# Zero fills moved from the SyncE queue to two large ScalarE transfers, and 32-row transposes for the sample tile

## The chip, the cores and the metric

The kernel runs on one core of a Trainium2 chip. The core has five engines: TensorE (PE, with its weight loads as PEld), VectorE (DVE), ScalarE (ACT), GpSimd (POOL) and SyncE (SP), which here only issues transfers. Sixteen DMA engines move data between device memory and on-chip memory. The metric is the device time in microseconds of one execution; less is better. The kernel before took 1564.55 us in the median of three executions (1564.07 to 1566.53).

## The reference

One step of a two-layer decoder over 256 prompt rows and 32 sample rows (8 requests of 4 tokens) of width 1024. Each layer adds a mixing sublayer and a channel sublayer:

```python
for l in range(DEPTH):                                     # DEPTH = 2
    # mixing: h = rmsnorm(x); p = h @ w_in, split into u, v, xb, q
    #   a = u * (W_s v + b)          gated, in chunks of 128
    #   b = multi-scale causal means of xb
    #   o = cross-attention of q into 256 memory rows
    x = x + concat(rmsnorm(a), rmsnorm(b), rmsnorm(o)) @ w_out
    # channel: h = rmsnorm(x)
    if l == 0: x = x + (silu(h @ wg) * (h @ wu)) @ wd        # dense, width 2816
    else:      x = x + sum over the 2 best of 8 experts of gate * swiglu_e(h)   # width 3584
y = rmsnorm(x)
```

Everything is float32. The outputs are the final rows of both groups and small caches of each layer.

## The kernel before, in words

**Precision.** Each float32 product is made of three matmuls (`mm3`, L307 to L311): high part by high part, high by low, low by high. ACT makes the high part of a weight chunk (`split_hi`, L293), DVE the low part (`split_lo`, L297).

**The stream.** All large weights are laid out as 402 chunks of 1 MB. SP loads them one after another into a ring of six buffers, `raw`; the load of chunk c waits until chunk c - 6, which had the same buffer, has its low part (`load_chunk`, L281 to L286). The high and low parts lie in rings of three. TensorE uses the chunks in order and counts them in `chunk_used`.

**The stages.** Layer 0: keys and values of the memory rows, mixing, then the dense channel sublayer with 22 chunks of gate and up weights (`C_UP` on) and 12 of down weights. Layer 1: mixing, then the router and the expert stage (336 chunks, from about 575 us to the end).

**The turns.** Before each of the large products the normalised rows `xn` (three tiles: 128, 128 and 32 rows) are transposed by TensorE, one block of 128 columns at a time (`turn`, L1280 to L1299, transposes at L1291), into one of two PSUM banks. ACT writes the high part of the block (`turn_hi`, L528), DVE the low part (`turn_lo`, L803), and TensorE then makes the block's share of the product. There are eight turns: two of the memory rows with tiles 0 and 1 alone, and per layer a mixing turn (product 6 matmuls a block), a merge turn (9 matmuls of 512 columns a block) and a channel turn (6 matmuls in layer 0; the router's 4 in layer 1), these six with all three tiles and 8 blocks each. On PE the transposes of block k stand ahead of the product of block k - 1.

**The third tile.** It has only 32 rows. The transposes before read all 128, so POOL clears `xn[:, 2, :]` at the start of each layer (L430, L438) and DVE waits for that (`xn_blank`) before it scales the 32 rows (L796).

**The slots.** The expert stage gathers and returns rows through two tables in device memory: `x_slots` (3072 rows of 4 KB) and `y_slots` (1024 rows). They are zeroed from one on-chip tile of zeros, 1 KB per descriptor. In the kernel before SP does this: behind each of 18 loads of up chunks it issues a fill of 160 rows of `x_slots`, and behind the last up chunk one of 192 rows and one of the last 128 rows of `y_slots` (L275; 3200 rows, 20 fills). POOL waits for all of them long after, before it scatters rows (L474).

**ACT at the start of the up stage.** Behind the channel turn's last `turn_hi` of layer 0 come, per chunk, the high part of the chunk two ahead and the silu of the chunk just made (L632 to L639). DVE makes the low part of the chunk two ahead and then the hidden rows of the chunk just made (L960 to L963). TensorE's chunk f waits for the low part of chunk f and for the hidden rows of chunk f - 2 (`H_out`).

## Time and profile before

| What | Value |
|---|---|
| three executions | 1566.53, 1564.07, 1564.55 us; median 1564.55 |
| the profiled one | 1566.53 us, of which its span is 1564.8 us |
| PE busy | 1478.5 us (94%) |
| DVE, ACT, POOL busy | 1164.8 us (74%), 956.1 us (61%), 81.8 us (5%) |
| mean granted clock of TensorE | 0.982 |
| chain that ended last | PE 86%, DVE 6%, ACT 4%, issue 2% |
| DMA moved | 456.83 MB, mean 292 GB/s |
| weight chunks | 402 of 1024 KB on SP's queue, median 7.0 us from issue to landing |
| first load of 512 KB, nothing ahead but 96 KB | 3.8 us to landing |
| fills of `x_slots` | 18 of 640 KB, 9.7 us; 1 of 768 KB, 8.7 us |
| fill of `y_slots` | 1 of 512 KB, 9.0 us |
| one high part (L293), one low part (L297) | mean 1915 ns, 2292 ns |

A time in the profile is in microseconds from the start of the span. "Busy" of PE comes from modelled ends of pipelined matmuls, so the starts of neighbouring instructions tell more than their lengths. The clock is what the throttle granted as a share of 2.4 GHz: 1.0 is 2.4 GHz, 0.5 is 1.2 GHz. In brackets behind an instruction stand the time for which its engine was idle before it and what ended that time. `SPq` and `ACTq` are the queues of SP and ACT, q1 and q10 in the DMA views.

### The profile page before, as it was taken

What the parts mean: (1) busy time and instruction counts of PE and PEld (TensorE: products, weight loads), DVE (VectorE), ACT (ScalarE), POOL (GpSimd) and SP (SyncE); (2) the same over time, 40 slices, a digit from 0 to 9 for tenths busy, and PEclk for the clock granted to TensorE, in tenths of its full rate; (3) what the DMA queues carried; (4) which work ended last, traced back from release to release, by engine and by line L of the source; (5) the groups of instructions that cost most, each with busy time, mean ns of one, the idle gap of its engine ahead of it and who ended that gap; (6) DMA issues with size and microseconds to landing.
All of it is one profiled execution on the core that took longest, in us unless ns stands there. A gap on an engine that the chain in (4) does not pass through costs nothing.

```text
span 1564.8 us, 21548 instructions
## 1 busy us (share of the span) xinstructions
PE 1478.5 (94%) x7632; PEld 1239.8 (79%) x7632; DVE 1164.8 (74%) x1058; ACT 956.1 (61%) x925; POOL 81.8 (5%) x107
## 2 busy tenths in 40 slices
PE   4899899999799869999999999999999999999996
PEld 3687699999788657888888888888888887888774
DVE  3635455544455368889898898889888889889997
ACT  4434354333344247777777777777777777777774
POOL 2001000000201030000000000000000000001011
PEclk9999999999899979999999999999999999999999
DMA  8445577542442239999999999999999999999992
GB/s 338 150 148 176 175 246 245 195 169 101 189 167 96 81 142 362 367 362 391 360 368 398 365 368 390 370 365 386 374 374 383 363 370 380 364 365 359 406 388 83
DMA packets 77097, 456.83 MB, mean 292 GB/s; under 512 B 7649, under 2 KB 20863, under 8 KB 25455
## 3 DMA queue, kind: packets, MB, share of 16 engines
q1 hardware_dynamic: 73086, 442.64, 75.4%
q10 hardware_dynamic: 2016, 7.34, 1.1%
q0 software_dynamic: 1952, 6.28, 1.0%
q8 instruction: 27, 0.44, 0.1%
q14 instruction: 16, 0.12, 0.0%
HBM read 434.63 MB, written 21.88 MB: 292 GB/s over the span
## 4 chain that ended last, share of the span: by engine, by line
PE 86%; DVE 6%; ACT 4%; issue 2%; POOL 1%; ACTq 0%; DMA 0%; DVEq 0%; POOLq 0%; SPq 0%
PE bank L309 28%; PE bank L311 27%; PE bank L310 27%; ACT whi L293 2%; DVE wlo L297 2%; PE bank L1644 2%; PE bank L1291 1%; ACT junk L519 1%; DVE hT_lo L803 1%; DVE x L1138 0%; DVE xn L796 0%; PE bank L1417 0%; ACT hT_hi L528 0%; POOL rstd L419 0%; PE bank L1622 0%
## 5 line engine op out<-in xcount | busy, mean ns | idle before, releaser
L297 DVE TENSOR_TENSOR wlo<-raw,whi 128x2048 fp32r<-128x2048 f32 x402 | 920.7, 2292 | 203.3 <-ACT whi L293 191.8
L293 ACT ACTIVATE whi<-raw 128x2048 fp32r<-128x2048 f32 x402 | 768.9, 1915 | 162.7 <-PE bank L311 162.3
L309 PE MATMUL bank<-whi,gT_hi 128*128 128x512 f32 x896 | 363.8, 406 | 1.8 <-DVE gT_lo L1143 1.8
L310 PE MATMUL bank<-wlo,gT_hi 128*128 128x512 f32 x896 | 353.3, 394 | 0.0
L311 PE MATMUL bank<-whi,gT_lo 128*128 128x512 f32 x896 | 352.7, 394 | 0.0
L311 PEld LDWEIGHTS bank<-whi,gT_lo 128*128 128x128 f32 x896 | 168.8, 188 | 39.6
L309 PEld LDWEIGHTS bank<-whi,gT_hi 128*128 128x128 f32 x896 | 168.7, 188 | 35.7 <-issue 2.0
L310 PEld LDWEIGHTS bank<-wlo,gT_hi 128*128 128x128 f32 x896 | 169.3, 189 | 34.1
L309 PE MATMUL bank<-whi,eT_hi 128*128 128x512 f32 x448 | 174.8, 390 | 1.9 <-DVE eT_lo L1158 1.9
L311 PE MATMUL bank<-whi,eT_lo 128*128 128x512 f32 x448 | 175.2, 391 | 0.0
L310 PE MATMUL bank<-wlo,eT_hi 128*128 128x512 f32 x448 | 174.6, 390 | 0.0
L309 PE MATMUL bank<-whi,hT_hi 128*128 128x512 f32 (+4 forms) x304 | 113.7, 374 | 14.4 <-DVE hT_lo L803 9.4
L309 PE MATMUL bank<-hT_hi,whi 128*128 128x288 f32 x384 | 117.1, 305 | 2.6 <-DVE hT_lo L803 2.3
L699 ACT ACTIVATE eT_hi<-bank 128x256 fp32r<-128x256 f32 x112 | 43.1, 385 | 123.7 <-PE bank L1644 123.7
L310 PE MATMUL bank<-hT_lo,whi 128*128 128x288 f32 x384 | 114.7, 299 | 0.0
L311 PE MATMUL bank<-hT_hi,wlo 128*128 128x288 f32 x384 | 114.7, 299 | 0.0
L310 PE MATMUL bank<-wlo,hT_hi 128*128 128x512 f32 (+4 forms) x304 | 110.1, 362 | 0.0
L311 PE MATMUL bank<-whi,hT_lo 128*128 128x512 f32 (+4 forms) x304 | 109.8, 361 | 0.0
L309 PEld LDWEIGHTS bank<-whi,eT_hi 128*128 128x128 f32 x448 | 84.1, 188 | 20.9 <-issue 1.5
L311 PEld LDWEIGHTS bank<-whi,eT_lo 128*128 128x128 f32 x448 | 84.1, 188 | 17.8
L310 PEld LDWEIGHTS bank<-wlo,eT_hi 128*128 128x128 f32 x448 | 84.1, 188 | 17.8
L528 ACT ACTIVATE hT_hi<-bank,const 128x288 fp32r<-128x288 f32 (+1 forms) x64 | 31.1, 493 | 84.7 <-PE bank L1291 83.9
(220 smaller groups left out, 1462.4 us busy)
## 6 DMA issues: line engine op xcount, KB each, us to landing
raw<-in_stream SPq DMA_DIRECT2D x402, 1024.0 KB, 7.0
x_slots<-zero SPq DMA_DIRECT2D x18, 640.0 KB, 9.7
rows_e<-x_slots ACTq DMA_DIRECT2D x7, 512.0 KB, 7.7
y_slots<-y_rows ACTq DMA_DIRECT2D x7, 512.0 KB, 8.6
table<-in_table SPq DMA_DIRECT2D x2, 896.0 KB, 14.4
const<-in_const SPq DMA_DIRECT2D x1, 1192.0 KB, 21.6
stage<-in_mem SPq DMA_DIRECT2D x2, 512.0 KB, 3.8
x<-in_x_prompt SPq DMA_DIRECT2D x1, 1024.0 KB, 10.8
```

Source lines behind the costliest of these rows:

```text
L293: nc.scalar.activation(whi[:, slot % SPL, :], raw[:, slot, :], ACT.Copy).then_inc(hi_ready, 1)
L297: nc.vector.tensor_tensor(wlo[:, slot % SPL, :], raw[:, slot, :], whi[:, slot % SPL, :].bitcast(F), ALU.subtract).then_inc(lo_ready, 1)
L309: nc.tensor.matmul(out, a_hi, b_hi, start=start, stop=False, **kw)
L310: nc.tensor.matmul(out, a_hi, b_lo, start=False, stop=False, **kw)
L311: return nc.tensor.matmul(out, a_lo, b_hi, start=False, stop=stop, **kw)
L519: last = nc.scalar.activation(junk[0:r, 0:src.shape[-1]], src[0:r, t, :], ACT.Square, accum_out=ss[0:r, n, t:t + 1])
L528: nc.scalar.activation(hT_hi[:, k, 0:n_tok], bank[k % 2][:, 0:n_tok], ACT.Copy, scale=gains[:, l, which, k:k + 1]).then_inc(turned_hi, 1)
L699: nc.scalar.activation(eT_hi[:, s % 2, :, :].rearrange("p a b -> p (a b)"), bank[4 + s % 2][:, 0:256], ACT.Copy).then_inc(S["eT_hi_out"], 1)
L803: V.scalar_tensor_tensor(out=hT_lo[:, k, 0:n_tok], in0=bank[k % 2][:, 0:n_tok], scalar=gains[:, l, which, k:k + 1], in1=hT_hi[:, k, 0:n_to ...
L1291: last = T.transpose(bank[k % 2][:, t * P:(t + 1) * P], xn[:, t, k * P:(k + 1) * P], ident)
L1644: last = T.transpose(bank[4 + s % 2][:, b * P:(b + 1) * P], eh[:, s % 2, b * P:(b + 1) * P], ident)
```

## The change

Three things are edited. The fills leave SP's queue; ACT issues two transfers instead, right behind the last `turn_hi` of layer 0's channel turn, one of all 3072 rows of `x_slots` and one of all 1024 rows of `y_slots`. The clearing of `xn[:, 2, :]` and the wait for it go. And the transposes in `turn` take as many rows as the tile has.

```diff
@@ block.sync
-            sp.wait_ge(S["zero_set"], 1)
             with nc.sync.Fori(0, UP_CH // RAWS) as i:
                 for j in range(RAWS):
                     c = C_UP + RAWS * i + j
                     load_chunk(sp, (c, c), (C_UP + j) % RAWS)
-                    fill(sp, x_slots[bass.ds((RAWS * i + j) * FILL, FILL), :], FILL)
...
-            fill(sp, x_slots[NE * SLOTS - FILL_LEFT:NE * SLOTS, :], FILL_LEFT)
-            fill(sp, y_slots[Y_ROWS:Y_ROWS + P, :], P)
@@ block.gpsimd
-            nc.gpsimd.memset(xn[:, 2, :], 0.0).then_inc(S["xn_blank"], 1)
...
                     pool.wait_ge(S["x_dense"], KD + 2)
-                    nc.gpsimd.memset(xn[:, 2, :], 0.0).then_inc(S["xn_blank"], 1)
                     zero_pair(qs)
...
-            pool.wait_ge(zero_filled, 16 * FILLS)
+            pool.wait_ge(zero_filled, 32)
@@ block.scalar
                 turn_hi(l, G_FFN, NT)
 
                 if l == 0:
+                    act.wait_ge(S["zero_set"], 1)
+                    blank = zero.rearrange("p (a d) -> p a d", a=1)
+                    nc.scalar.dma_start(x_slots.rearrange("(p a) (b d) -> p (a b) d", p=P, b=4),
+                                        blank.to_broadcast([P, NE * SLOTS // P * 4, D // 4])).then_inc(zero_filled, 16)
+                    nc.scalar.dma_start(y_slots.rearrange("(p a) (b d) -> p (a b) d", p=P, b=4),
+                                        blank.to_broadcast([P, 4 * NE, D // 4])).then_inc(zero_filled, 16)
                     act.sem_inc(y_saved, 16)
@@ block.vector
-                dve.wait_ge(S["xn_blank"], l + 1)
@@ block.tensor, turn
                     for t in tiles:
-                        last = T.transpose(bank[k % 2][:, t * P:(t + 1) * P], xn[:, t, k * P:(k + 1) * P], ident)
+                        r = ROWS[t]
+                        last = T.transpose(bank[k % 2][:, t * P:t * P + r], xn[0:r, t, k * P:(k + 1) * P],
+                                           ident[0:r, 0:r])
```

How the instructions stand. On PE, in the merge turn of layer 0, the transposes of one block and the head of the product, before (`L1291` is the transposes, `xn` their input, `L309` the first matmul of `mm3`):

```order
L1291 MATMUL bank<-const,xn 128x128 [waits turned_lo]
L1291 MATMUL bank<-const,xn 128x128 x2
L309 MATMUL bank<-whi,hT_hi 128x512 [waits turned_lo]
L310 MATMUL bank<-wlo,hT_hi 128x512
L311 MATMUL bank<-whi,hT_lo 128x512
```

and with the change, where the lines are numbered ten to nine lower (`L1281` is the transposes, `L299` the first matmul):

```order
L1281 MATMUL bank<-const,xn 128x128 [waits turned_lo]
L1281 MATMUL bank<-const,xn 128x128
L1281 MATMUL bank<-const,xn 128x32
L299 MATMUL bank<-whi,hT_hi 128x512 [waits turned_lo]
L300 MATMUL bank<-wlo,hT_hi 128x512
L301 MATMUL bank<-whi,hT_lo 128x512
```

Nothing changed its place; the third transpose of each block now takes 32 rows and writes 32 columns, in 48 blocks.

On ACT, from the end of layer 0's channel turn to the first silu of the up stage, before (`L528` is `turn_hi`, `L293` the high part of a chunk, `L638` the silu):

```order
L528 ACTIVATE hT_hi<-bank,const 128x288 [waits turned] x7
L632 UNCONDITIONAL_BRANCH
L632 ISA
L292 ISA [waits raw_full2]
L293 ACT_TABLE_LOAD
L293 ACTIVATE whi<-raw 128x2048 [waits chunk_used]
L637 REGISTER_ALU
L638 ACT_TABLE_LOAD
L638 ACTIVATE sg<-bank 128x288 [waits chunk_used]
```

and with the change (`L512`, `L283` and `L628` are the same three; `L617` and `L619` the new transfers, in descriptors of 256 elements):

```order
L512 ACTIVATE hT_hi<-bank,const 128x288 [waits turned] x7
L617 DMA x_slots<-zero 12288x1x256 [waits zero_set]
L619 DMA y_slots<-zero 4096x1x256
L622 UNCONDITIONAL_BRANCH
L622 ISA
L282 ISA [waits raw_full2]
L283 ACT_TABLE_LOAD
L283 ACTIVATE whi<-raw 128x2048 [waits chunk_used]
```

The two transfers stand ahead of the high part of the third up chunk (`C_UP + 2`) and of the silu of the first. On SP the loop over the up chunks holds only the loads now, and its 20 fills are gone.

## Rows read from the trace of the kernel before

**Rows 1.** Windows, up stage: busy us (instructions) PE, PEld, DVE, ACT, POOL; clock; DMA; GB/s.

```profile
200.00:220.00 20.00, 20.00 (x153) 20.00 (x152) 13.97 (x16) 10.33 (x10) 0.00 (x0) 1.00 0.83 284
```

**Rows 2.** Timeline, PE, layer 0's merge turn: start us, us, engine, line, op, names.

```profile
147.07 0.49 PE L1291 MATMUL bank<-const,xn 128*128 128x128 f32 x3
147.32 0.48 PE L309 MATMUL bank<-whi,hT_hi 128*128 128x512 f32 x1
```

**Rows 3.** Timeline, PE, expert stage, round the one 32-row transpose (L1629).

```profile
1423.87 0.56 PE L1629 MATMUL bank<-const,sel 128*128 128x128 f32 x3
1424.36 0.50 PE L309 MATMUL bank<-whi,gT_hi 128*128 128x512 f32 x1
```

**Rows 4.** Source line L1629, PE: ns min/median/max, first and last start, shapes.

```profile
L1629 PE MATMUL bank<-const,sel x3: 243/272/273, 1423.9 to 1424.2; 128*128 128x128 f32 x2, 32*128 32x32 f32 x1
```

**Rows 5.** Timeline, PE, layer 0's channel turn.

```profile
192.22 0.49 PE L1291 MATMUL bank<-const,xn 128*128 128x128 f32 x3
192.74 0.40 PE L309 MATMUL bank<-hT_hi,whi 128*128 128x288 f32 x1
```

**Rows 6.** Timeline, POOL, DVE and PE, start of layer 1's first turn.

```profile
412.46 0.95 POOL L438 MEMSET xn<- 128x1024 f32 x1
413.36 2.02 POOL L423 MEMSET qs_hi<- 128x2304 f32 x1
413.45 2.46 DVE L796 TENSOR_SCALAR xn<-x,rstd 32x1024 f32<-32x1024 f32 x1 [1.35 <-POOL xn L438]
...
416.06 1.51 PE L1291 MATMUL bank<-const,xn 128*128 128x128 f32 x6 [8.62 <-DVE xn L796]
...
421.83 0.84 PE L1291 MATMUL bank<-const,xn 128*128 128x128 f32 x3
```

**Rows 7.** Timeline, ACT, PE and DVE, where the up stage begins.

```profile
196.70 0.50 ACT L528 ACTIVATE hT_hi<-bank,const 128x288 fp32r<-128x288 f32 x1 [0.92 <-PE bank L1291]
...
198.52 1.92 ACT L293 ACTIVATE whi<-raw 128x2048 fp32r<-128x2048 f32 x1
...
198.72 0.29 PE L309 MATMUL bank<-hT_hi,whi 128*128 128x288 f32 x1
...
200.47 2.29 DVE L297 TENSOR_TENSOR wlo<-raw,whi 128x2048 fp32r<-128x2048 f32 x1 [2.71 <-ACT whi L293]
...
203.61 0.46 DVE L963 TENSOR_TENSOR HT_lo<-hf,HT_hi 128x288 f32 x1
```

**Rows 8.** Tile x_slots, issue instructions: ns min/median/max, first and last start.

```profile
L275 SPq DMA_DIRECT2D x_slots<-zero x19: 561/561/704, 126.4 to 280.4; - x19
...
L730 ACTq DMA_DIRECT2D rows_e<-x_slots x7: 356/360/3650, 599.6 to 1321.8; - x7
```

**Rows 9.** DMA view of 285.2 to 288.2 us, fill packets nearly alone.

```profile
DMA packets 962, 1.05 MB, mean 351 GB/s; under 512 B 24, under 2 KB 949, under 8 KB 949
```

**Rows 10.** Timeline, issues of SP and ACT at 828 us.

```profile
828.08 0.33 SPq L286 DMA_DIRECT2D raw<-in_stream  x1
...
829.00 0.36 ACTq L709 DMA_DIRECT2D y_slots<-y_rows  x1
```

**Rows 11.** DMA view, 829.4 to 833.0 us: queue, kind: packets, MB, share.

```profile
q1 hardware_dynamic: 160, 1.19, 96.8%
q10 hardware_dynamic: 1, 0.00, 0.3%
```

**Rows 12.** DMA view of 833.5 to 834.5 us.

```profile
q10 hardware_dynamic: 58, 0.24, 57.6%
q1 hardware_dynamic: 26, 0.17, 40.8%
```

**Rows 13.** Timeline, SP's issues round layer 0's channel turn.

```profile
177.27 0.34 SPq L286 DMA_DIRECT2D raw<-in_stream  x1
...
202.94 0.34 SPq L286 DMA_DIRECT2D raw<-in_stream  x1
```

**Rows 14.** Page, part 6: line, engine, op, count, KB each, us to landing.

```profile
stage<-in_mem SPq DMA_DIRECT2D x2, 512.0 KB, 3.8
```

More of the change, by code:

```diff
@@ L63 @@
 Y_ROWS = (NE - 1) * P
-FILL = NE * SLOTS // (UP_CH - UP_CH % RAWS) // 32 * 32
-FILL_LEFT = NE * SLOTS - FILL * (UP_CH - UP_CH % RAWS)
 SETTLES = 7
@@ L264, in build @@
             "y_hi_out", "y_out", "y_last_out", "scat_done", "x_added", "fin_out",
-            "to_row_out", "from_row_out", "got_added", "zero_set", "xn_blank", "ticked", "settled")}
+            "to_row_out", "from_row_out", "got_added", "zero_set", "ticked", "settled")}
         zero_filled, x_spread, rows_in, y_saved, got_in = (
@@ L270, in build @@
         block = ctx.enter_context(nc.Block())
-        def fill(eng, rows, n):
-            blank = zero.rearrange("p (a d) -> p a d", a=1)
-            eng.dma_start(rows.rearrange("r (b d) -> (r b) d", b=4).rearrange("(p a) d -> p a d", p=P),
-                          blank.to_broadcast([P, n // 32, D // 4])).then_inc(zero_filled, 16)
-        FILLS = UP_CH // RAWS * RAWS + 2
         def load_chunk(sp, c, slot):
```

## The prediction

> **What bounds the kernel now.** I read the page first: TensorE is busy 94% of the span and carries 86% of the chain that ended last, so what counts is every moment in which TensorE is late. Then the windows of layer 0's up stage, where the fills will go: PE is busy in all of its 20 us, the DMA engines for 0.83 of it [rows 1]. Then the timelines of the turns, and at last the DMA view of short stretches, to learn how the two issuing queues share the engines. The 153 matmuls of [rows 1] at 48 per chunk give 20 x 48 / 153 = 6.27 us of PE per up chunk. Before the change the fills stretch the landing of chunks, but TensorE never waits for a chunk in this stage; so taking them off SP's queue gives nothing back, and I book it at 0. The question is what the edits add.
>
> **Part 1: the 32-row transposes.** With three 128-row transposes the product's first matmul starts 147.32 - 147.07 = 0.25 us after the first transpose [rows 2]. The kernel holds one place where two 128-row transposes are followed by a 32-row one, the form that the change makes, then a 128-row matmul. There the same distance is 1424.36 - 1423.87 = 0.49 us [rows 3], though the small transpose itself is 0.03 us shorter (243 against 272 ns) [rows 4]. So the array empties before and after the small one, and a block costs 0.24 us more of PE. There are 6 turns x 8 blocks = 48 of them.
>
> The Trainium skill has this as a rule (TensorEngine Tiling (Array Packing), Key Properties): a change of tiling mode drains TensorE. Here the trace agrees, with 0.49 against 0.25 us. By the page's promise of speed for small tiles one would expect a gain; it needs neighbours of the same mode, which these transposes don't have.
>
> How much of 0.24 counts depends on the block. In a merge turn five blocks of eight look like [rows 2], with no wait: 5 x 0.24, and some 0.2 in the three that wait, 1.4 us; two such turns, 2.8 us. In a channel turn of layer 0 or a mixing turn blocks alternate: one has its product 0.52 us behind its transposes [rows 5], so 0.27 of it is a wait, the next has it 0.25 behind and no wait. Over a pair the cost is 0.48 less the 0.27 of wait: 0.21. Three pairs and 0.2 for the first two blocks make 0.8 us; three such turns, 2.4 us. In the router's turn most blocks wait anyway: 0.3 us. Together +5.5 us. The ends: no wait hides anything, 48 x 0.24 = +11.5; nothing drains and a third of each 0.25 us shrinks with its columns to a quarter, 48 x 0.06 = -3.0.
>
> **Part 2: the clearing of tile 2.** In layer 0 it lies far ahead of its use. In layer 1 the memset of 0.95 us stands between the last rstd and the scaling of tile 2, and PE waits 8.62 us in all for these rows [rows 6]. The scaling then took 2.46 us, with the next memset on POOL beside it; that memset now starts 0.95 us earlier, so the collision stays. I take -0.95; ends 0 and, if DVE gets in ahead of the memset, some 1.7 more, -2.6.
>
> **Part 3: the issue of the two transfers on ACT.** ACT is free at 196.70 + 0.50 = 197.2 us [rows 7]. Hidden behind the transfers are the high part of chunk 2 of the stage and the silu of chunk 0; DVE waits for these, and PE for DVE. PE began chunk 1 at 198.72 and will want chunk 2 at 198.72 + 6.27 = 205.0; the low part is there at 200.47 + 2.29 = 202.76, the hidden rows at 204.07 [rows 7]. So ACT may be late by 0.9 us; the rest is a PE stall. SP's fills took 0.70 us at most and 0.56 in the median; but ACT's own first transfer took 3.65 us where the median of its seven is 0.36 [rows 8]. If the large ones cost by instruction, ACT is held 0.70 + 0.56, about 1.3 us (0.4 us of stall), or with the first-use cost 4.2 us (3.3 us of stall). I lean to the latter. The trace has no fill of more than 768 KB, so the upper end is open; it is a rival below.
>
> **Part 4: the 16.8 MB ahead of the stream.** 4096 rows of 4 KB are 16384 packets of 1 KB, against 12800 before, and they now stand in one piece. Where fill packets ran nearly alone they moved 351 GB/s over 3.0 us [rows 9]: 16.78 MB take 48 us. The stretch begins with a gap, so I take 44. Does SP's next chunk pass them? At 829.00 ACT issues a 512 KB save, 0.9 us behind a chunk on SP's queue [rows 10]. From 829.4 to 833.0 the save's queue q10 moved one packet, q1 160 [rows 11], of which 1.19 MB at 8 KB, some 145, are data: the rest of an older chunk and the 128 packets of the one issued just ahead. Then q10 moved 58 in 1 us [rows 12]. The save's queue was empty, and it still went behind all that SP had issued first. So I expect the two queues to be served in the order of issue, and a chunk issued after the fills to wait for their end.
>
> SP's loads stop at 177.27 and go on at 202.94 [rows 13], after the fills' issue. The one at 202.94 waited for the low part of chunk 2 of the stage, so it is chunk 8. PE wants chunk 8 at 198.72 + 7 x 6.27 = 242.6. The fills are issued from 197.2 on and begin to move some 1 us after the first issue ends. By the 3.65 us of issue they end at 197.2 + 3.65 + 1 + 44 = 245.9; the chunk needs some 4 us more (512 KB with little ahead landed in 3.8 [rows 14]; twice the bytes, less the start that the fills cover), then 1.92 for the high and 2.29 for the low part [rows 7]: 254.1, 11.5 us late. By the 0.7 us of issue it is 8.5 us late. I take 10, and part 3's stall is within it. The five chunks behind it follow at the DMA engines' full rate, more than PE's 6.27 us a chunk asks for, and are early again.
>
> After such a wait the clock is low. Behind the 8.62 us wait at 416.06 three transposes still took 0.84 us at 421.83 instead of 0.49 [rows 6]: 1.2 in place of 2.4 GHz for 6 us or so, half the work undone, +3 us.
>
> **The sum.** +5.5 - 0.95 + 10 + 3 = +17.6 us. The profiled execution took 1566.53, 1.7 more than its span of 1564.8, so it would become 1584.1. It lies 2.0 above the median of the three; against that, 1582.1. Forecast 1582 us.
>
> **Rivals.**
> A. *The chunk passes the fills.* If the engines take turns between the queues, a chunk of 8 packets per engine waits for a share of the fills only, and there are 39 us from 202.94 to 242.6. For it: q1 moved 26 packets beside q10's 58 [rows 12]; against it, the 3.6 us of [rows 11] in which the save got nothing. Then only parts 1 to 3 count: +5.5 - 0.95 + 2.5 = +7, 1571.5 us. The Trainium skill says so (DMA: Bandwidth & Descriptors, Queues, rings and completion order): each engine goes round the queue rows, one packet of descriptors at a time. By that rule the sum is A's; the rows above speak against it, for 145 packets are more than one chunk's 128, but they come from transfers of 8 packets per engine and not of 768.
> B. *ACT is held until the transfers are nearly through.* With 768 and 256 packets per engine to place, the issue instructions may block; in the trace no issue sat behind that many. ACT is back at about 240, chunk 2 has its low part at 244 and PE stands for 39 us: +5.5 - 0.95 + 40 + 3, 1612 us.
> C. *Faster: the small transposes pay.* Place: the 48 third transposes. If their cost goes with their columns, part 1 is its lower end of -3.0; with part 2 and 0.4 of part 3 the sum is -3.5, 1561 us. It decides at the distance from first transpose to product: under 0.25 us it is a gain, over it a loss. [rows 3] says 0.49. It needs A's sharing as well.
>
> **How the numbers follow.** The forecast 0.55, A 0.30, B 0.07, C 0.08. A difference of 0.2% (3.1 us) is about what measuring this kernel can tell from none. The forecast and B are slower; A is mostly slower, but if half of the draining hides and the issue costs 0.4 it ends at +2: 0.08 to the same. C gives 0.04 faster, 0.04 the same. So 0.04, 0.12, 0.84. The range goes from A's low side, 1567, to the forecast with the fills at four fifths of the measured rate over a long stretch and a full 11.5 of draining: 44 us become about 55 and the sum about 33, 1598. B and C are left out. The forecast's own range is 1576 to 1592.
>
> **What would show it.** Part 1: first transpose to first product matmul 0.49 us in the merge turns. Part 2: the scaling of tile 2 in layer 1 ends near 415.0 plus the shift. Part 3: the new issues on ACT 0.7 or 3.7 us long. Part 4: no packets of q1 for some 44 us behind ACT's issue, PE waiting for DVE's low part of the stage's chunk 8 near 245, and a low clock behind it. A shows q1 and q10 side by side and no wait there; B an issue tens of us long. The forecast is wrong if the transposes' distance stays 0.25 or the chunk lands before 238.

## The result, and the profile of the changed kernel

The changed kernel took 1604.58 us (median of 4 runs, 1601.80 to 1605.46). The kernel before, run beside it on the same chip, took 1565.54 us (median of 4, 1564.07 to 1568.47). The ratio is 1.0244, with a 95% interval of 1.0224 to 1.0265: 39.0 us slower. The prediction was 1582 with a range of 1567 to 1598; the direction was right, the size was short by 23 us. Of these, 1.0 us is the other median of the kernel before (1564.55 when the prediction was made).

The profiled execution took 1607.63 us, 3 us above the median; its span is 1605.9 us and the mean granted clock 0.970 (0.982 before). From the page of the changed kernel, parts 2, 4, 5 and 6. `L299` is the first matmul of `mm3`, `L952` the hidden rows' low part, `L619` the second of the two new transfers:

```profile
PEclk9999869999989998999999999999999999999999
...
PE 86%; DVE 5%; ACT 3%; issue 2%; ACTq 2%; POOL 1%; DMA 0%; DVEq 0%; POOLq 0%; SPq 0%
PE bank L299 27%; PE bank L301 27%; PE bank L300 27%; ACT whi L283 2%; ACTq L619 2%; DVE wlo L287 2%; PE bank L1635 2%; PE bank L1281 1%; ACT junk L503 1%; ACT hT_hi L512 0%; DVE x L1127 0%; DVE hT_lo L793 0%; DVE xn L786 0%; PE bank L1408 0%; PE bank L1613 0%
...
L299 PE MATMUL bank<-hT_hi,whi 128*128 128x288 f32 x384 | 119.2, 310 | 29.7 <-DVE HT_lo L952 27.9
...
x_slots<-zero ACTq DMA_DIRECT2D x1, 12288.0 KB, 34.8
y_slots<-zero ACTq DMA_DIRECT2D x1, 4096.0 KB, 55.7
```

The chain has a member that it had not before: ACTq L619, 2% of the span. An issue instruction, of a kind that took 0.56 us in the median of [rows 8], is on the path that sets the end. Beside it stands one wait of TensorE of 27.9 us. The timeline of ACT at this place shows the instruction itself (start us, us, engine, line, op; in brackets the idle time before and what ended it):

```profile
203.19 0.50 ACT L512 ACTIVATE hT_hi<-bank,const 128x288 fp32r<-128x288 f32 x1 [0.88 <-PE bank L1281]
203.20 0.68 ACTq L617 DMA_DIRECT2D x_slots<-zero  x1
203.92 28.51 ACTq L619 DMA_DIRECT2D y_slots<-zero  x1
232.78 1.28 ACT L283 ACT_TABLE_LOAD   x1 [29.09 <-issue]
234.07 1.91 ACT L283 ACTIVATE whi<-raw 128x2048 fp32r<-128x2048 f32 x1
```

The first transfer, the larger, was issued in 0.68 us. The second held ACT for 28.51 us. In [rows 7] the high part of chunk 2 of the stage starts at 198.52, 1.8 us after the start of the last `turn_hi`; here it starts at 234.07, 30.9 us after. The windows (columns as in [rows 1], which was 20.00 us of PE at clock 1.00) show what that did:

```profile
200.00:220.00 20.00, 11.58 (x81) 10.51 (x79) 1.64 (x4) 1.50 (x3) 0.00 (x0) 0.89 0.84 298
220.00:240.00 20.00, 0.33 (x1) 0.33 (x2) 3.86 (x5) 7.18 (x7) 0.00 (x0) 0.50 1.09 387
240.00:260.00 20.00, 20.00 (x142) 20.00 (x142) 12.36 (x13) 6.03 (x5) 0.00 (x0) 0.93 0.94 366
```

TensorE has nothing to do from about 212 to 240 us and comes back at a lower clock. The fill moves at 387 GB/s meanwhile.

Two smaller places. The timeline of PE, in the merge turn (which answers to [rows 2]) and at the start of layer 1 (which answers to [rows 6]):

```profile
156.39 0.55 PE L1281 MATMUL bank<-const,xn 128*128 128x128 f32 x3
156.87 0.50 PE L299 MATMUL bank<-whi,hT_hi 128*128 128x512 f32 x1
...
453.10 1.76 PE L1281 MATMUL bank<-const,xn 128*128 128x128 f32 x6 [9.69 <-DVE xn L786]
...
456.82 0.87 PE L1281 MATMUL bank<-const,xn 128*128 128x128 f32 x3
457.62 0.61 PE L299 MATMUL bank<-hT_hi,whi 128*128 128x288 f32 x1
```

From the first transpose to the product it is 156.87 - 156.39 = 0.48 us, as in [rows 3], where it was 0.25. At the low clock it is 0.80. And TensorE waits 9.69 us for tile 2, where it waited 8.62 before: the clearing is gone, yet the wait is longer. The timelines of POOL and DVE show where it comes from:

```profile
448.44 2.02 POOL L409 MEMSET qs_hi<- 128x2304 f32 x1
450.39 2.02 POOL L409 MEMSET qs_lo<- 128x2304 f32 x1
...
448.52 4.43 DVE L786 TENSOR_SCALAR xn<-x,rstd 32x1024 f32<-32x1024 f32 x1 [0.45 <-POOL rstd L405]
```

The scaling of 32 rows starts 0.08 us after POOL begins to zero the query tables and ends at 452.95, 0.54 us after both memsets are done. In [rows 6] it took 2.46 us and ended 0.53 us after the first of them. In both kernels it started right behind the start of the first memset, by 0.09 us in the kernel before and by 0.08 here; and the second memset of the kernel before, the one that the scaling got in ahead of, took 2.56 us and not 2.02:

```profile
415.31 2.56 POOL L423 MEMSET qs_lo<- 128x2304 f32 x1
```

### The profile page after: what moved, and what is told of

It is laid out like the page before. It is cut to its first block, busy times and chain, and to the rows that moved or that the text cites. A ratio compares the mean times of both kernels' runs of the same rounds, so it can differ in the third digit from the quotient of the medians.

```text
span 1605.9 us, 21488 instructions
## 1 busy us (share of the span) xinstructions
PE 1493.6 (93%) x7632; PEld 1245.8 (78%) x7632; DVE 1166.7 (73%) x1058; ACT 956.6 (60%) x925; POOL 81.7 (5%) x105
## 4 chain that ended last, share of the span: by engine, by line
PE 86%; DVE 5%; ACT 3%; issue 2%; ACTq 2%; POOL 1%; DMA 0%; DVEq 0%; POOLq 0%; SPq 0%
PE bank L299 27%; PE bank L301 27%; PE bank L300 27%; ACT whi L283 2%; ACTq L619 2%; DVE wlo L287 2%; PE bank L1635 2%; PE bank L1281 1%; ACT junk L503 1%; ACT hT_hi L512 0%; DVE x L1127 0%; DVE hT_lo L793 0%; DVE xn L786 0%; PE bank L1408 0%; PE bank L1613 0%
## 5 line engine op out<-in xcount | busy, mean ns | idle before, releaser
L283 ACT ACTIVATE whi<-raw 128x2048 fp32r<-128x2048 f32 x402 | 769.0, 1915 | 163.6 <-PE bank L301 163.2
L299 PE MATMUL bank<-whi,gT_hi 128*128 128x512 f32 x896 | 364.4, 407 | 1.9 <-DVE gT_lo L1132 1.9
L299 PEld LDWEIGHTS bank<-whi,gT_hi 128*128 128x128 f32 x896 | 169.1, 189 | 35.9 <-issue 2.1
L300 PEld LDWEIGHTS bank<-wlo,gT_hi 128*128 128x128 f32 x896 | 169.6, 189 | 34.2
L299 PE MATMUL bank<-whi,eT_hi 128*128 128x512 f32 x448 | 174.7, 390 | 1.0 <-DVE eT_lo L1147 1.0
L299 PE MATMUL bank<-hT_hi,whi 128*128 128x288 f32 x384 | 119.2, 310 | 29.7 <-DVE HT_lo L952 27.9
L299 PE MATMUL bank<-whi,hT_hi 128*128 128x512 f32 (+4 forms) x304 | 115.4, 380 | 12.4 <-DVE hT_lo L793 7.5
L299 PEld LDWEIGHTS bank<-whi,eT_hi 128*128 128x128 f32 x448 | 84.1, 188 | 19.6 <-issue 1.5
L299 PEld LDWEIGHTS bank<-hT_hi,whi 128*128 128x128 f32 x384 | 74.2, 193 | 31.8 <-DVE HT_lo L952 28.2
```

The source lines that it names most:

```text
L283: nc.scalar.activation(whi[:, slot % SPL, :], raw[:, slot, :], ACT.Copy).then_inc(hi_ready, 1)
L299: nc.tensor.matmul(out, a_hi, b_hi, start=start, stop=False, **kw)
L300: nc.tensor.matmul(out, a_hi, b_lo, start=False, stop=False, **kw)
```

## The experiments

Ten kernels were run, in three groups; each has its own runs of the kernel before beside it (medians 1566.3, 1566.42 and 1565.08 us). "+" is the difference of the medians.

### The parts one by one: transposes, then fills

The kernel before with the small transposes and nothing else (the clearing, its wait and the fills stay):

```diff
-                        last = T.transpose(bank[k % 2][:, t * P:(t + 1) * P], xn[:, t, k * P:(k + 1) * P], ident)
+                        r = ROWS[t]
+                        last = T.transpose(bank[k % 2][:, t * P:t * P + r], xn[0:r, t, k * P:(k + 1) * P],
+                                           ident[0:r, 0:r])
```

> The kernel before with the 32-row transposes alone (the clearing of tile 2 and its wait stay, the fills stay on SP). Theory D (the array empties round each small transpose, 0.24 us a block, partly hidden by waits): +5 to +8 us over before, ratio 1.003 to 1.005. Rival (the turns' lateness in the changed kernel comes from elsewhere, the transposes are free): within 1 us of before.

Measured: 1575.59 us, ratio 1.0055 (1.0034 to 1.0075), +9.3, above the +5 to +8 that was expected; the rival (within 1 us of before) is out. The six turns, from the first transpose to the first product matmul behind the last, grew by this much against the trace of before:

| turn | e1_transposes | e9_zero_late | by the prediction |
|---|---|---|---|
| mixing, layer 0 | 0.76 | 0.75 | 0.8 |
| merge, layer 0 | 2.12 | 0.75 | 1.4 |
| channel, layer 0 | 1.03 | 1.71 | 0.8 |
| mixing, layer 1 | 2.12 | 0.52 | 0.8 |
| merge, layer 1 | 0.99 | 3.73 | 1.4 |
| router | 1.47 | 1.04 | 0.3 |
| sum | 8.5 | 8.5 | 5.5 |

(The second kernel is told below; it has the same transposes.) The timeline of PE in e1_transposes shows both kinds of block, in the merge turn and in the channel turn (here `L1292` and `L309`):

```profile
154.48 0.55 PE L1292 MATMUL bank<-const,xn 128*128 128x128 f32 x3
154.96 0.50 PE L309 MATMUL bank<-whi,hT_hi 128*128 128x512 f32 x1
...
191.75 0.87 PE L1292 MATMUL bank<-const,xn 128*128 128x128 f32 x3
192.56 0.61 PE L309 MATMUL bank<-hT_hi,whi 128*128 128x288 f32 x1
```

At full clock 0.48 us, 0.23 more than before. At the low clock 0.81 us, where the kernel before has 0.49 (188.74 to 189.23 in its trace): 0.32 more. That much is the price of the small transpose itself. The rest goes with the clock: in the turns that grew most, blocks run at the low clock that ran at the full one before. The mean granted clock was 0.83 in the merge turn of layer 0 (0.91 before), 0.63 in the mixing turn of layer 1 (0.69) and 0.63 in the router's (0.74), and they grew by 2.12, 2.12 and 1.47 us. In the changed kernel, which has the same transposes, the clock was 0.91, 0.69 and 0.73 there, and they grew by 0.90, 1.15 and 0.49 us. The difference, 3.2 us, is an estimate of the clock's share of the 8.5. It is read off single executions; no run isolates it.

The changed kernel with the old transposes, the clearing and its wait put back, so that only the fills differ from before:

```diff
-                        r = ROWS[t]
-                        last = T.transpose(bank[k % 2][:, t * P:t * P + r], xn[0:r, t, k * P:(k + 1) * P],
-                                           ident[0:r, 0:r])
+                        last = T.transpose(bank[k % 2][:, t * P:(t + 1) * P], xn[:, t, k * P:(k + 1) * P], ident)
...
+            nc.gpsimd.memset(xn[:, 2, :], 0.0).then_inc(S["xn_blank"], 1)
...
+                dve.wait_ge(S["xn_blank"], l + 1)
```

> The changed kernel with the old 128-row transposes, the clearing and its wait put back, so that the two large fills on ACT are all that differs from before. Theory H (ACT is held by the issue of its second fill): an issue of 28 us again, +31 to +34 us, ratio 1.020 to 1.022. If the parts do not add up (a wait in one hides the other's cost) it is over +36 or under +29.

Measured: 1596.71 us, ratio 1.0191 (1.0173 to 1.0209), +30.4, just short of the expected +31 to +34. Its timelines of ACT and PE, and its window of the 20 us behind the wait:

```profile
194.09 28.51 ACTq L621 DMA_DIRECT2D y_slots<-zero  x1
...
229.85 0.61 PE L299 MATMUL bank<-hT_hi,whi 128*128 128x288 f32 x1 [27.94 <-DVE HT_lo L955]
...
229.85:249.85 20.00, 20.00 (x132) 20.00 (x133) 12.67 (x13) 6.38 (x6) 0.00 (x0) 0.86 0.96 371
```

ACT was held 28.51 us again and TensorE waited 27.9 us once for the hidden rows. So the fills are three quarters of the loss, and the transposes most of the rest.

### What holds ACT

The changed kernel with the two issues in the other order:

```diff
-                    nc.scalar.dma_start(x_slots.rearrange("(p a) (b d) -> p (a b) d", p=P, b=4),
-                                        blank.to_broadcast([P, NE * SLOTS // P * 4, D // 4])).then_inc(zero_filled, 16)
                     nc.scalar.dma_start(y_slots.rearrange("(p a) (b d) -> p (a b) d", p=P, b=4),
                                         blank.to_broadcast([P, 4 * NE, D // 4])).then_inc(zero_filled, 16)
+                    nc.scalar.dma_start(x_slots.rearrange("(p a) (b d) -> p (a b) d", p=P, b=4),
+                                        blank.to_broadcast([P, NE * SLOTS // P * 4, D // 4])).then_inc(zero_filled, 16)
```

> The changed kernel with the fill of y_slots (256 packets an engine) issued ahead of that of x_slots (768). Theory H1 (a second transfer on a queue is held until only some 110 packets an engine are left of the first): x's issue takes (256 - 112) / 23.6 per us = 6 us plus 1 us of start, PE is 6 to 7 us late there, in all +13 to +17 us. Rival H2 (held until the first has moved entirely): 12 us, +18 to +21. Rival H3 (held by what stands in the second transfer itself): x's issue longer than 28 us, +40 or more. Rival F of the prediction (the stream waits for the end of all fills): +22 or more, with PE waiting for the stage's chunk 8.

Measured: 1583.8 us, ratio 1.0108 (1.0088 to 1.0128), +17.5. From its timeline of ACT:

```profile
200.32 0.68 ACTq L617 DMA_DIRECT2D y_slots<-zero  x1
201.03 7.62 ACTq L619 DMA_DIRECT2D x_slots<-zero  x1
209.01 1.28 ACT L283 ACT_TABLE_LOAD   x1 [8.20 <-issue]
```

Whichever stands second is held, and for a time that goes with the size of the first. TensorE waited 7.0 us for the hidden rows. The time is half a microsecond above what H1 gave (+13 to +17) and half below H2's (+18 to +21); the length of the hold decides between them, 7.62 us where H1 said 7 and H2 12.

One transfer of all 16 MB in place of two (`x_slots` was made 1024 rows longer and takes all of it; the 128 rows of `y_slots` that are needed as zero are filled by SP as before):

```diff
-        x_slots = nc.dram_tensor("x_slots", [NE * SLOTS, D], F, kind="Internal").ap()
+        x_slots = nc.dram_tensor("x_slots", [NE * SLOTS + 8 * P, D], F, kind="Internal").ap()
...
             for c in range(C_UP + UP_CH // RAWS * RAWS, C_DOWN):
                 load_chunk(sp, (c, c), c % RAWS)
+            sp.wait_ge(S["zero_set"], 1)
+            sp.dma_start(y_slots[Y_ROWS:Y_ROWS + P, :].rearrange("p (b d) -> p b d", b=4),
+                         zero.rearrange("p (a d) -> p a d", a=1).to_broadcast([P, 4, D // 4])).then_inc(zero_filled, 16)
...
-                                        blank.to_broadcast([P, NE * SLOTS // P * 4, D // 4])).then_inc(zero_filled, 16)
+                                        blank.to_broadcast([P, (NE * SLOTS // P + 8) * 4, D // 4])).then_inc(zero_filled, 16)
-                    nc.scalar.dma_start(y_slots.rearrange("(p a) (b d) -> p (a b) d", p=P, b=4),
-                                        blank.to_broadcast([P, 4 * NE, D // 4])).then_inc(zero_filled, 16)
```

> The changed kernel with one single fill of 4096 rows on ACT, into an x table made 1024 rows longer, and the last 128 rows of y_slots filled by SP behind the last up chunk as before. The bytes are as in the changed kernel, the second transfer on ACT is gone. Theory H1: the issue takes 0.7 us, the stream's chunks are served beside the fill, only the transposes are left: +5 to +8 us. Rival F (a chunk issued behind the fill waits for its end): chunk 8 comes 5 to 10 us late and the clock falls, +14 to +20 us. Rival (ACT is held by any transfer that large): +35.

Measured: 1577.4 us, ratio 1.0062 (1.0042 to 1.0081), +11.1, near what the transposes and the longer wait in layer 1 make (9.3 + 1.1). H1's +5 to +8 was too low by the price of the transposes, as in e1_transposes; rival F's +14 to +20 isn't reached. Its timelines of ACT and of SP:

```profile
201.86 0.68 ACTq L620 DMA_DIRECT2D x_slots<-zero  x1
202.91 1.28 ACT L283 ACT_TABLE_LOAD   x1 [0.55 <-issue]
...
208.63 7.37 SPq L276 DMA_DIRECT2D raw<-in_stream  x3
```

and two stretches of its DMA view (queue, kind: packets, MB, share of the 16 engines), 208.63 to 213.34 us and 214 to 216 us; q10 is ACT's queue, q1 SP's:

```profile
q10 hardware_dynamic: 1665, 1.70, 106.3%
...
q1 hardware_dynamic: 88, 0.72, 86.4%
q10 hardware_dynamic: 88, 0.09, 12.9%
```

16 MB behind one issue hold nobody. The first packet of the chunk issued at 208.63 starts at 213.34, 4.7 us later, and 1665 pieces of the fill pass in between, 104 per engine. (With nothing ahead the start takes about 1 us: in the kernel before, the chunk issued at 202.94 had its first packet at 203.91.) After that the queues take turns, 88 packets and 88. Since a stream packet is 8 KB and a fill piece 1 KB, the stream has most of the bandwidth, and TensorE never waits for a chunk in this stage.

The changed kernel with pieces of 2 KB (a zero tile of 512 columns in place of 256), the same bytes:

```diff
-        zero = sb("zero", [P, 256])
+        zero = sb("zero", [P, 512])
...
-                    nc.scalar.dma_start(x_slots.rearrange("(p a) (b d) -> p (a b) d", p=P, b=4),
-                                        blank.to_broadcast([P, NE * SLOTS // P * 4, D // 4])).then_inc(zero_filled, 16)
-                    nc.scalar.dma_start(y_slots.rearrange("(p a) (b d) -> p (a b) d", p=P, b=4),
-                                        blank.to_broadcast([P, 4 * NE, D // 4])).then_inc(zero_filled, 16)
+                    nc.scalar.dma_start(x_slots.rearrange("(p a) (b d) -> p (a b) d", p=P, b=2),
+                                        blank.to_broadcast([P, NE * SLOTS // P * 2, D // 2])).then_inc(zero_filled, 16)
+                    nc.scalar.dma_start(y_slots.rearrange("(p a) (b d) -> p (a b) d", p=P, b=2),
+                                        blank.to_broadcast([P, 2 * NE, D // 2])).then_inc(zero_filled, 16)
```

> The changed kernel with a zero tile of 512 columns, so that each piece of a fill is 2 KB and not 1 KB: x has 384 pieces for each of the 16 engines in place of 768, y 128 in place of 256; the bytes are the same. In the changed kernel the second issue held ScalarE until about 112 pieces of x per engine were left, with y first until about 94 were left. Theory N (the queue takes the next issue when some 100 pieces of an engine are left, whatever their size): at the same 387 GB/s a 2 KB piece takes 85 ns on its engine, so the hold is about 0.7 + (384 - 103) x 0.085 = 24 to 25 us, and the time is about 3 to 4 us below the changed kernel's, 1600 to 1602. Theory B (what counts is bytes or time left): the hold stays at 28 to 29 us and the time within 1 us of the changed kernel's. If larger pieces go faster through the engines, both shrink by that ratio, which the bytes moved in the hold tell.

Measured: 1601.3 us, ratio 1.0218 (1.0193 to 1.0243), +34.9. Its timeline of ACT and its DMA view from 212 to 216 us:

```profile
200.05 0.68 ACTq L617 DMA_DIRECT2D x_slots<-zero  x1
200.76 24.40 ACTq L619 DMA_DIRECT2D y_slots<-zero  x1
...
DMA packets 800, 1.64 MB, mean 410 GB/s; under 512 B 0, under 2 KB 0, under 8 KB 800
```

When the second issue was let through, the first transfer's pieces left per engine were (from the DMA view between issue and release, divided by 16):

| kernel | pieces of the first | moved | left | hold |
|---|---|---|---|---|
| changed kernel | 768 of 1 KB | 10527 / 16 = 658 | 110 | 28.51 us |
| e3_y_first | 256 of 1 KB | 2629 / 16 = 164 | 92 | 7.62 us |
| e5_2kb | 384 of 2 KB | 4751 / 16 = 297 | 87 | 24.40 us |

By pieces the three agree, about 100. By bytes they don't: 110, 92 and 174 KB per engine. The higher rate (410 against 387 GB/s) alone would have made the hold some 26.9 us (28.51 x 387 / 410). That an issue waits until about 100 pieces per engine are left is theory N; three sizes bear it out. It is a count read from outside, and what unit keeps it isn't shown.

The wait of SP's chunk behind the fills is another thing, and it doesn't follow that count. The first chunk issued after the fills had 104 pieces of 1 KB per engine pass ahead of it in e4_one_fill, and 104 in e3_y_first and e8_y_later as well; in e5_2kb, where the chunk was issued at 231.24 and first moved at 235.51, it was

```profile
q10 hardware_dynamic: 869, 1.75, 105.1%
```

54 pieces of 2 KB per engine: as many bytes, and half the pieces. In the changed kernel, where the chunk came late (issued at 238.49, first packet at 242.16), it was 86 of 1 KB. What bounds this wait stays open.

The repair: the changed kernel with the second issue behind the up stage's loop (it falls at 335.09 us and takes 0.55 us):

```diff
-                    nc.scalar.dma_start(y_slots.rearrange("(p a) (b d) -> p (a b) d", p=P, b=4),
-                                        blank.to_broadcast([P, 4 * NE, D // 4])).then_inc(zero_filled, 16)
                     act.sem_inc(y_saved, 16)
...
+                    nc.scalar.dma_start(y_slots.rearrange("(p a) (b d) -> p (a b) d", p=P, b=4),
+                                        blank.to_broadcast([P, 4 * NE, D // 4])).then_inc(zero_filled, 16)
                     act.sem_inc(S["yT_out"], 2)
```

> The changed kernel with one line moved: the y fill's issue stands on ScalarE's program after the loop of the first layer's up-projection and not right behind the x fill's issue. Theory H (the second issue is what holds ScalarE, because the first transfer's pieces are still outstanding): neither issue takes over 1.5 us, ScalarE starts its split of the next chunk at once, and the time is that of the single 16 MB fill, 1576 to 1579. Rival R (the loss is the fill's traffic beside the stream, and the hold only sits on top of slack): above 1590.

Measured: 1576.61 us, ratio 1.0068 (1.0047 to 1.0089), +10.2. Theory H holds, and the place of one issue is worth 28.8 us (39.0 less 10.2).

### How small the transpose is

The kernel before with the third transpose cut to 64 rows and columns (`r = max(ROWS[t], 64)` in the first diff above):

> The kernel before, with the third tile's transposes cut to 64 rows and 64 columns and not to 32; the clearing and its wait stay, the fills stay with SyncE. Cutting to 32 cost 9.3 us. Theory D (any weight load that fills part of the array's rows makes its neighbours wait for the array to drain, so that the next full matmul comes 0.24 us later in each block): the same price, +8 to +10 us, 1574 to 1577, and the matmul after each turn's first transpose again at about 0.49 us. Theory S (the price comes from how small the transpose is, since a short one cannot cover the next load): about half, +3 to +6 us.

Measured: 1577.32 us, ratio 1.0073 (1.0051 to 1.0095), +10.9, not less than the 9.3 of 32 rows. Its merge turn, timeline of PE, and the group of its transposes by shape:

```profile
150.94 0.59 PE L1292 MATMUL bank<-const,xn 128*128 128x128 f32 x3
151.46 0.50 PE L309 MATMUL bank<-whi,hT_hi 128*128 128x512 f32 x1
...
L1292 PE MATMUL bank<-const,xn x176: 270/272/473, 11.5 to 563.5; 128*128 128x128 f32 x128, 64*128 64x64 f32 x48
```

0.52 us from the first transpose to the product. The time is just above what theory D gave (+8 to +10), and theory S (+3 to +6) is out: what is paid for is that one of three transposes uses only part of the array, not how small a part. Rows and columns were cut together in both kernels, so which of the two counts isn't shown.

### The wait at the start of layer 1

The kernel before with POOL's work at this place in another order:

```diff
+                if l:
+                    pool.wait_ge(S["x_dense"], KD + 2)
+                    nc.gpsimd.memset(xn[:, 2, :], 0.0).then_inc(S["xn_blank"], 1)
                 power(event(l, E_MIX01), N_MIX, D, 0, 2, second)
                 power(event(l, E_MIX2), N_MIX, D, 2, 3, second)
                 if l:
-                    pool.wait_ge(S["x_dense"], KD + 2)
-                    nc.gpsimd.memset(xn[:, 2, :], 0.0).then_inc(S["xn_blank"], 1)
+                    pool.wait_ge(turned_lo, KD * use(1, G_MIX) + 1)
                     zero_pair(qs)
```

> The kernel before with nothing of the change but its aim at the clearing: in layer 1 GpSimd clears the third tile before the two norms' powers, where it sits idle, and zeroes the pair of query tables only once the first block of the mixing turn is done, so that VectorE's scaling of tile 2 neither waits for the clearing nor runs beside GpSimd's clearing work. In the kernel before this scaling starts 0.95 us late and takes 2.46 us where the same one takes 0.74 to 0.8 elsewhere. Theory C (the contention is what makes it 2.46): the mixing turn of layer 1 starts 2.3 to 2.7 us earlier and the time falls by 1.5 to 3 us, to about 1563 to 1564. Theory W (only the wait counts, the 2.46 has another cause): -0.95 us. Rival: zeroing the tables later delays the queries, since they are needed some 15 us later; then no gain or a loss.

Measured: 1566.64 us in 12 runs, ratio 1.0001 (0.9989 to 1.0013). Its timelines of DVE and PE:

```profile
412.61 0.74 DVE L798 TENSOR_SCALAR xn<-x,rstd 32x1024 f32<-32x1024 f32 x1 [0.53 <-POOL rstd L419]
...
413.50 1.51 PE L1293 MATMUL bank<-const,xn 128*128 128x128 f32 x6 [6.08 <-DVE xn L798]
```

The local effect is all there: 0.74 us in place of 2.46, and TensorE's wait is 6.08 us in place of 8.62. The time didn't follow: theory C's 1563 to 1564 was missed. In the profiled execution the merge turn of layer 1 began 2.72 us earlier than in the trace of before and lasted 1.53 us longer. Windows of both at that place, e7_memset_early first:

```profile
500.00:510.00 10.00, 9.19 (x42) 6.37 (x40) 6.07 (x11) 5.47 (x12) 1.42 (x3) 0.83 0.29 105
```

and the kernel before:

```profile
500.00:510.00 10.00, 7.76 (x48) 5.80 (x48) 5.99 (x12) 7.33 (x19) 2.21 (x4) 1.00 0.31 107
```

The clock was 0.83 there and 1.00 in the kernel before. The router's turn took 0.55 us more, and at about 1327 us, behind a wait of TensorE of some 2 us that both have, the clock fell to 0.72 over 6 us in the one and not in the other, 1.57 us. Whether such a dip belongs to the kernel or to the execution, two traces can't tell. e10_best below has both again: its merge turn of layer 1 ran at 0.91, as in e7_memset_early (1.00 in the kernel before), and took 1.45 us more. Of this case's twelve traces nine have the later dip, and the kernel before, e1_transposes and e6_64rows don't; with one trace a kernel that leaves the question open.

The same at the changed kernel (with the y fill later), where the clearing is gone:

```diff
                 if l:
-                    pool.wait_ge(S["x_dense"], KD + 2)
+                    pool.wait_ge(turned_lo, KD * use(1, G_MIX) + 1)
                     zero_pair(qs)
```

> The changed kernel with the y fill's issue later, as in e8_y_later, and one more edit: in layer 1 GpSimd zeroes the pair of query tables only after the first block of the mixing turn. In every kernel without the clearing of tile 2 the zeroing starts within 0.1 us of VectorE's scaling of tile 2, which then takes 4.43 us, and TensorE stands 9.69 us at the start of that turn (8.62 with the clearing in place, 6.08 where all of this clearing work was kept away from the scaling). Theory Z (the removed clearing let the zeroing start earlier and cover the whole scaling): the scaling takes 0.74 us, TensorE stands 6.0 to 6.1 us, and the time is 1 to 4 us below that of e8_y_later, 1573 to 1576. Rival (the 4.43 us has to do with the 32-row turn or the fills): it stays above 2 us.

Measured: 1570.35 us in 10 runs, ratio 1.0042 (1.0027 to 1.0057), +5.3; against e8_y_later 4.9 us less. Its timelines of DVE and PE:

```profile
416.35 0.74 DVE L786 TENSOR_SCALAR xn<-x,rstd 32x1024 f32<-32x1024 f32 x1 [0.45 <-POOL rstd L405]
...
417.23 1.76 PE L1281 MATMUL bank<-const,xn 128*128 128x128 f32 x6 [6.00 <-DVE xn L786]
```

4.43 us became 0.74 and the wait 6.00. Theory Z holds for the scaling and the wait. The time fell by more than the 3.7 us of wait, and below the 1573 to 1576 expected; that rest has no cause shown.

### The candidate

The kernel before with the fills on ACT, x early and y late, and POOL's order of e7_memset_early; transposes of 128 rows. Its edits are those of the diffs above.

> The candidate: the fills as in e8_y_later (x at the start of the up stage, y at its end, both on ScalarE), the third transposes of 128 rows as before, the clearing of tile 2 in layer 1 moved ahead of the powers and the zeroing of the query tables behind the first block of the turn, as in e7_memset_early. By the parts: e8_y_later stood 10.2 us over the kernel before, of which the transposes are 9.3 and the slower scaling 1.1, so the fills by themselves come to about nothing; TensorE's wait in layer 1 is 2.5 us shorter. Theory P (the parts add): 1562 to 1565, a ratio of 0.997 to 0.9995. Rival (what the shorter wait gives is taken back by a lower clock in the turns that follow, as in e7_memset_early, whose ratio was 1.0001): 1565 to 1568, no difference that can be measured.

Measured: 1563.31 us in 12 runs (1562.24 to 1567.67) against 1565.08 in 23, ratio 0.9988 (0.9976 to 1.0001). It beats the changed kernel by some 40 us. Against the kernel before it is 1.8 us lower by the medians, with an interval that just reaches 1: a gain is likely and not shown, and the rival (no difference that can be measured) isn't excluded. Its profile is of an execution of 1567.22 us, the upper end of its runs, so its span says nothing on this.

### The parts added up

| kernel | transposes | layer 1's wait against 8.62 | TensorE's wait for hidden rows | sum | measured |
|---|---|---|---|---|---|
| changed kernel | 9.3 | +1.1 | 27.9 | 38.3 | 39.0 |
| e2_fills_act | | | 27.9 | 27.9 | 30.4 |
| e3_y_first | 9.3 | +1.1 | 7.0 | 17.4 | 17.5 |
| e4_one_fill | 9.3 | +1.1 | | 10.4 | 11.1 |
| e5_2kb | 9.3 | +1.1 | 23.8 | 34.2 | 34.9 |
| e8_y_later | 9.3 | +1.1 | | 10.4 | 10.2 |
| e9_zero_late | 9.3 | -2.6 | | 6.7 | 5.3 |
| e7_memset_early | | -2.5 | | -2.5 | +0.2 |
| e10_best | | -2.5 | | -2.5 | -1.8 |

The first column is what e1_transposes measured, the others are waits read from the traces. All but two rows agree to 1.4 us. Where the fills replace SP's twenty and nothing is held, they come to about nothing, as the prediction had booked it.

## Why the prediction was wrong, step by step

**What bounds the kernel** was read rightly: TensorE's lateness is the time, and taking the fills off SP gave nothing back.

**Part 1** (the small transposes, +5.5) had the mechanism, the sign and the size of one block right: 0.48 us where 0.49 was read from [rows 3]. The sum was mis-sized: +9.3 by the medians (the interval's lower end, 0.34%, is 5.3), 8.5 us in the traces. Where the granted clock stayed as it was before, a mixing turn of layer 0 cost 0.75 for the 0.8 forecast and a merge turn 0.75 to 1.0 for 1.4, so those terms were even high. A mixing turn of layer 1 (1.15) and a channel turn (1.0) cost more than 0.8, and the router's 0.5 more than 0.3. What was left out is the clock: a block at the low level pays 0.32 and not 0.23, and more of them ran there. That it makes up the rest is read from the traces and not tested. Rival C is refuted by the same rows.

**Part 2** (the clearing, -0.95) had the wrong sign. The text said that the collision stays, and it did: the scaling again started right behind the first memset. But it ended only behind the second one and not between the two: 4.43 us and not 2.46, +1.07 us of wait. That the memsets make it so is shown by e9_zero_late, which moved them away and had 0.74; why the second got in ahead of the scaling here and not in the kernel before stays open. The forecast moved the start of the operation and took its 2.46 us along as if fixed; a duration that [rows 6] show beside another engine's work has to be taken as uncertain when that work moves. The Trainium skill has GpSimd's SBUF interfaces shared with VectorE, with contention for some of VectorE's instructions (GPSIMD Engine Reference, Specifications); this case's traces agree for this one, with 0.74 us alone and 4.43 us beside two memsets.

**Part 3** (ACT held 4.2 us) is the step that failed most. It priced an issue as an instruction that costs either 0.70 us or a first-use 3.65 us. The first new issue took 0.68 us, so there was no first-use cost. The second took 28.51, since it stood behind 768 pieces per engine on the same queue. That is rival B's mechanism, given 0.07 and put outside the range. Its size was 1612 and not 1604.6 because it let ACT go when the transfers are nearly through, and the release came with about 110 of 768 pieces of x left and all of y still to come: 27.9 us of standing TensorE and not 39. The Trainium skill says that starting transfers from several engines saves only the sequencer's time to initiate them, which is usually small beside the transfer (DMA: Bandwidth & Descriptors, Issuing engines are not separate DMA queues). The traces agree for every first issue (0.68 us) and differ for the second, where the measurement decides: 28.51 us.

**Part 4** (chunk 8 waits for all 16.8 MB, +10) is refuted. In e4_one_fill the chunk issued at 208.63 had its first packet 4.7 us later, and then q1 and q10 moved 88 packets each. So a chunk waits for some microseconds of the work ahead of it, not for the transfer: 104 pieces of the fill's 1024 per engine. [rows 11] are such a wait too: 160 packets, 10 per engine, passed in the 3.6 us. The prediction read the first 3.6 us of sharing and drew a line through them, though [rows 12] showed the sharing begin. Rival A had this right; its rule, that each DMA engine goes round the queues and takes a packet from each (the Trainium skill, DMA: Bandwidth & Descriptors, Queues, rings and completion order), agrees with 88 beside 88. A's time was 1571.5; the kernels in which nothing is held took 1577.4 and 1576.6, the difference being for the most part parts 1 and 2.

**The clock** (+3 behind the stall) was put too high for the changed kernel: 0.93 over the 20 us behind it is an estimate of 1.4 us. In e2_fills_act it was 0.86, 2.8 us by the same working, and 2.5 us are left over there.

So the +17.6 was 21.4 us short of 39.0: 3.8 in part 1, 2.0 in part 2, and 17.9 in parts 3 and 4 (27.9 in place of 10), less 2.3 of the 3 booked for the clock, since the other terms leave 0.7. The upper end of the range was also added up short: by its own terms it is 17.6 + 11 + 6 = 34.6 and not 33, which would have made it 1599 and changed nothing.

## What to carry to other kernels

Price an issue by what is still outstanding on its own queue: here a first large transfer cost its engine 0.7 us, and a second behind it the whole first one less about 100 pieces per engine. Put the second where the first has landed (e8_y_later), or make one transfer of two (e4_one_fill). An engine that nobody waits for might do as well; that wasn't tried. When an instruction is deleted, look at what moves up into its place, and at which neighbour's work lies beside it: a measured duration may not move along unchanged. And one small transpose among full ones on TensorE cost more here than the padding that it saved.

## What the runs showed of the hardware

- An issue on ACT's queue behind a large transfer is held until about 87 to 110 pieces per DMA engine are left of it: 28.51, 7.62 and 24.40 us for 768, 256 and 384 pieces.
- The first chunk on the other queue that met a running fill had its first packet 3.7 to 4.7 us after its issue, where one with nothing ahead needed 0.97 us; after that it had every second packet.
- Pieces of 2 KB from one on-chip tile moved at 410 GB/s, pieces of 1 KB at 387.
- VectorE's scaling of 32 rows took 0.74 us alone, 2.46 and 4.43 us beside GpSimd's memsets, and each time ended about 0.5 us after a memset did.
- One transpose of 64x64 or 32x32 in place of 128x128 among full ones made the next full matmul 0.23 to 0.27 us later at full clock and 0.32 us at the low one.
- A gain of 2.5 us ahead of the merge turn was not there at the end in one kernel, and 1.5 us of it had gone to a clock of 0.83 where it had been 1.00. How far such stretches follow from the kernel stays open.
